# Part of the next layer's input norm moved into the FFN phase of a four-layer hybrid backbone

## The diff under test

The input norm of layers 1 to 3 is no longer a stage of its own. After the FFN's second unit, columns 0 to 1536 are normalised in four ranges; after the third unit, columns 1536 to 2304 in two. Layer 0 keeps its norm. Modulation constants get two copies, the FFN reads its own input from a new `h2T_d`, and the ring for `w_ada` shrinks from three buffers to two, its products now coming one iteration after the load instead of two.

```diff
-                sbt("f_wada", [128, 3, KD, 512], BF16) as wada_h:
+                sbt("f_wada", [128, 2, KD, 512], BF16) as wada_h:
...
                 if t < 12:
-                    T.dma_op("pool", wada[:, t % 3], W["w_ada"][l + 1, :, :, t * 512:(t + 1) * 512], writes=(wadaB[t % 3],))
-                g = t - 2
+                    T.dma_op("pool", wada[:, t % 2], W["w_ada"][l + 1, :, :, t * 512:(t + 1) * 512], writes=(wadaB[t % 2],))
+                g = t - 1
...
-                    T.dma_op("sp", h2u[:, :, pos:pos + sc1 - sc0], hT_d[:, :, sc0:sc1], reads=tuple(TB["h"][i] for i in tis), writes=(h2B,))
+                    T.dma_op("sp", h2u[:, :, pos:pos + sc1 - sc0], h2T_d[:, :, sc0:sc1], reads=tuple(TB["h2"][i] for i in tis), writes=(h2B,))
...
+                if l + 1 < n_layers:
+                    ui = units.index(unit)
+                    if ui == 1:
+                        while ada_t[0] < 13:
+                            ada_tick()
+                        layer_consts(l + 1)
+                        norm_modulate(l + 1, 0, hT_d, TB["h"], rngs=[(0, 256), (256, 768), (768, 1280), (1280, 1536)])
+                    elif ui == 2:
+                        norm_modulate(l + 1, 0, hT_d, TB["h"], rngs=[(1536, 1792), (1792, 2304)])
...
-        layer_consts(l)
-        norm_modulate(l, 0, hT_d, TB["h"])
-        T.barrier()
+        if l == 0:
+            layer_consts(l)
+            norm_modulate(l, 0, hT_d, TB["h"])
+            T.barrier()
```

More of the change, by code:

```diff
@@ L325, in build @@
     mT_d = dscr("mT_d", (128, KD, NT))
+    h2T_d = dscr("h2T_d", (128, KD, NT))
     dbg_x = dscr("dbg_x", (128, KD, NT), F32) if debug else None
-    TB = {nm: [Buf(f"{nm}{i}") for i in range(len(TILES))] for nm in ("h", "att", "yf", "hg", "m")}
+    TB = {nm: [Buf(f"{nm}{i}") for i in range(len(TILES))] for nm in ("h", "att", "yf", "hg", "m", "h2")}
     def sb(name, shape, dt=F32):
@@ L353, in build @@
     silu_c = sb("silu_c", (128, KD, 2), BF16)
-    lay = sb("lay", (128, 6, KD, 2))
-    layB = Buf("lay")
+    lay2 = sb("lay", (128, 2, 6, KD, 2))
+    layB2 = [Buf("lay0"), Buf("lay1")]
     PS = [nc.alloc_psum_tensor(f"ps{i}", [128, 512], F32).ap() for i in range(8)]
@@ L413, in load_w, with norm_modulate @@
         T.dma_op(q, dst, src, writes=(buf,))
-    def norm_modulate(l, which, dst_d, dstB, pre=None, tiles=None):
+    def norm_modulate(l, which, dst_d, dstB, pre=None, tiles=None, rngs=None):
         i_sh, i_gs = (0, 1) if which == 0 else (3, 4)
+        lay, layB = lay2[:, l % 2], layB2[l % 2]
+        if rngs is None:
+            tl_ = list(range(len(TILES))) if tiles is None else list(tiles)
+            rngs = [TILES[ti] for ti in tl_]
+        else:
+            tl_ = list(range(len(rngs)))
+        ovl = lambda t0, t1: [i for i, (a_, b_) in enumerate(TILES) if a_ < t1 and b_ > t0]
         with sbt("nm_sq", [128, 2, 512], BF16) as sq_h, \
@@ L427, in norm_modulate, with stage1 @@
             pend = {}
-            def stage1(ti):
-                t0, t1 = TILES[ti]
+            def stage1(i_):
+                t0, t1 = rngs[i_]
                 w = t1 - t0
+                xb = tuple(XB[i] for i in ovl(t0, t1))
                 pm, pmB = psum("acc")
@@ L436, in stage1 @@
                     T.op("act", lambda e, k=k, b=b: e.activation(out=sq[:, b, :w], in_=xT[:, k, t0:t1], func=AF.Square),
-                         reads=(XB[ti],), writes=(sqB[b],))
+                         reads=xb, writes=(sqB[b],))
                     for d in T._deps((sqB[b], cstB), (pmB,) if k == 0 else ()):
@@ L444, in stage1, with stage2 @@
                     T._record(dep, (sqB[b], cstB), (pmB,))
-                pend[ti] = (pm, pmB)
-            def stage2(ti):
-                t0, t1 = TILES[ti]
+                pend[i_] = (pm, pmB)
+            def stage2(i_):
+                t0, t1 = rngs[i_]
                 w = t1 - t0
-                col = 1 if ti == 0 else 0
-                pm, pmB = pend.pop(ti)
-                rb = ti % 2
+                col = 1 if t0 < C else 0
+                xb = tuple(XB[i] for i in ovl(t0, t1))
+                pm, pmB = pend.pop(i_)
+                rb = i_ % 2
                 T.op("act", lambda e: e.activation(out=rs[:, rb, :w], in_=pm[:, :w], func=AF.Ln, scale=1.0 / D, bias=eps_t[:, 0:1]),
@@ L459, in stage2 @@
                         out=tmp[:, b, :w], in0=xT[:, k, t0:t1], scalar=lay[:, i_gs, k, col:col + 1], in1=rs[:, rb, :w],
-                        op0=ALU.mult, op1=ALU.mult), reads=(XB[ti], layB, rsB[rb]), writes=(tmpB[b],))
+                        op0=ALU.mult, op1=ALU.mult), reads=xb + (layB, rsB[rb]), writes=(tmpB[b],))
                     T.op("act", lambda e, k=k, b=b: e.activation(
@@ L463, in stage2 @@
                         reads=(tmpB[b], layB), writes=(hB[rb],))
-                T.dma_op("sp", dst_d[:, :, t0:t1], hh[:, rb, :, :w], reads=(hB[rb],), writes=(dstB[ti],))
-            tl_ = list(range(len(TILES))) if tiles is None else list(tiles)
+                T.dma_op("sp", dst_d[:, :, t0:t1], hh[:, rb, :, :w], reads=(hB[rb],), writes=tuple(dstB[i] for i in ovl(t0, t1)))
             if pre is not None:
                 pre(tl_[0])
-            stage1(tl_[0])
-            for i_, ti in enumerate(tl_):
-                if i_ + 1 < len(tl_):
+            stage1(0)
+            for i_ in range(len(rngs)):
+                if i_ + 1 < len(rngs):
                     if pre is not None:
                         pre(tl_[i_ + 1])
-                    stage1(tl_[i_ + 1])
-                stage2(ti)
+                    stage1(i_ + 1)
+                stage2(i_)
     def layer_consts(l):
+        lay, layB = lay2[:, l % 2], layB2[l % 2]
         for idx, ch in ((0, 0), (2, 2), (3, 3), (5, 5)):
@@ L976, in pre @@
                     T.mm(pmB, pm[:, :w], [(wout[:, k, oc * 128:(oc + 1) * 128], mt[:, b, k, :w]) for k in range(KD)], reads=(woB, mtB[b]))
-                    T.op("dve", lambda e, pm=pm, oc=oc: e.scalar_tensor_tensor(out=xT[:, oc, t0:t1], in0=pm[:, :w], scalar=lay[:, 2, oc, col:col + 1],
+                    T.op("dve", lambda e, pm=pm, oc=oc: e.scalar_tensor_tensor(out=xT[:, oc, t0:t1], in0=pm[:, :w], scalar=lay2[:, l % 2, 2, oc, col:col + 1],
                                                                            in1=xT[:, oc, t0:t1], op0=ALU.mult, op1=ALU.add),
-                         reads=(pmB, layB, XB[ti]), writes=(XB[ti],))
-            norm_modulate(l, 1, hT_d, TB["h"], pre=pre, tiles=seq2)
+                         reads=(pmB, layB2[l % 2], XB[ti]), writes=(XB[ti],))
+            norm_modulate(l, 1, h2T_d, TB["h2"], pre=pre, tiles=seq2)
         T.barrier()
@@ L995, in ffn @@
                 sbt("f_cu", [128, 2, 2, 768], F32) as cu_h, sbt("f_wd", [128, 2, NJ, 128], BF16) as wd_h, \
-                sbt("f_wada", [128, 3, KD, 512], BF16) as wada_h:
+                sbt("f_wada", [128, 2, KD, 512], BF16) as wada_h:
             a_sb, h2u, wup, cu, wd, wada = a_h.ap(), h2_h.ap(), wup_h.ap(), cu_h.ap(), wd_h.ap(), wada_h.ap()
-            wadaB = [Buf("fwada0"), Buf("fwada1"), Buf("fwada2")]
+            wadaB = [Buf("fwada0"), Buf("fwada1")]
             ada_t = [0]
@@ L1012, in ada_tick @@
                         T.mm(pmB, pm[:, 2 * ff:2 * ff + 2],
-                             [(wada[:, g % 3, k, ff * 128:(ff + 1) * 128], silu_c[:, k, :]) for k in range(KD)],
-                             reads=(wadaB[g % 3], cstB))
+                             [(wada[:, g % 2, k, ff * 128:(ff + 1) * 128], silu_c[:, k, :]) for k in range(KD)],
+                             reads=(wadaB[g % 2], cstB))
                     T.op("dve", lambda e, pm=pm, g=g: e.tensor_tensor(
@@ L1101, in ffn @@
                         T.op("dve", lambda e, pm=pm, oc=oc, a0=a0, a1=a1, col=col: e.scalar_tensor_tensor(
-                            out=xT[:, oc, a0:a1], in0=pm[:, :a1 - a0], scalar=lay[:, 5, oc, col:col + 1], in1=xT[:, oc, a0:a1],
-                            op0=ALU.mult, op1=ALU.add), reads=(pmB, layB) + tuple(XB[i] for i in tis), writes=tuple(XB[i] for i in tis))
+                            out=xT[:, oc, a0:a1], in0=pm[:, :a1 - a0], scalar=lay2[:, l % 2, 5, oc, col:col + 1], in1=xT[:, oc, a0:a1],
+                            op0=ALU.mult, op1=ALU.add), reads=(pmB, layB2[l % 2]) + tuple(XB[i] for i in tis), writes=tuple(XB[i] for i in tis))
+                if l + 1 < n_layers:
[7 more added lines that the diff above has]
+                        norm_modulate(l + 1, 0, hT_d, TB["h"], rngs=[(1536, 1792), (1792, 2304)])
         T.barrier()
```

## The program it belongs to

```python
for l in range(DEPTH):
    mx = split(silu_c @ w_ada[l] + b_ada[l], 6)      # and mc for the context tokens
    hx = modulate(rms_norm(x, norm_mix[l]), mx[0], mx[1])
    y_x = merge(attention(hx), fourier(hx), rglru(hx), gates(hx), w_out[l])
    x = x + mx[2] * y_x
    x = x + mx[5] * conv_ffn(modulate(rms_norm(x, norm_ffn[l]), mx[3], mx[4]), w_up[l], ..., w_down[l])
    # the same for the 256 context tokens
return rms_norm(x, final_norm)
```

## Where the time went without the edit

| | us |
|---|---|
| time, median of 4 runs | 10321.9 (10116.8 to 10410.9) |
| the profiled execution's own time | 10134.2 |
| its span on the slowest core, 7 | 10133.2 |
| TensorE matmul busy | 6930.9 (68%) |
| VectorE busy | 3987.6 (39%) |
| ScalarE busy | 3549.3 (35%) |
| GpSimd busy | 1631.3 (16%) |
| chain that ended last, by engine | TensorE 49%, DMA 22%, VectorE 11%, issue 8%, ScalarE 7% |

### One profiled run, no edit

One profiled execution on the slowest core, in us unless ns is written; L12 is line 12 of the kernel. 1 busy time (PEld: TensorE's weight loads), 2 busy tenths in 40 slices (PEclk: granted clock), 3 DMA queues, 4 the chain that ended last, 5 costly groups with the idle time before them and its releaser, 6 DMA issues.

```text
span 10133.2 us, 119829 instructions; the slowest of 8 cores (9995.0 to 10133.2 us)
## 1 busy us (share of the span) xinstructions
PE 6930.9 (68%) x34860; PEld 3297.7 (33%) x34860; DVE 3987.6 (39%) x5783; ACT 3549.3 (35%) x6340; POOL 1631.3 (16%) x1720
## 2 busy tenths in 40 slices
PE   1886447678588644767858873577785887377797
PEld 0323123354232312335422231234542223123554
DVE  1651421444365152144536515115453541512454
ACT  2571421322357141142336615114233661411333
POOL 0000222122100022212200003221220000321121
PEclk9998668899799867888979986788897987577777
DMA  6103345365300425437430042543743014163444
GB/s 120 34 14 112 80 107 139 79 106 96 79 29 14 120 72 119 128 85 118 89 79 18 25 123 59 129 131 77 119 86 78 16 32 121 49 142 107 98 83 89
DMA packets 767924, 861.82 MB, mean 85 GB/s; under 512 B 60096, under 2 KB 697536, under 8 KB 765760
## 3 DMA queue, kind: packets, MB, share of 16 engines
q0 software_dynamic: 214912, 331.91, 20.9%
q1 hardware_dynamic: 552384, 522.24, 16.8%
HBM read 1094.17 MB, written 91.75 MB: 117 GB/s over the span
## 4 chain that ended last, share of the span: by engine, by line
PE 49%; DMA 22%; DVE 11%; issue 8%; ACT 7%; POOL 2%; SPq 1%; DVEq 0%; ACTq 0%; POOLq 0%
PE ps L123 42%; PE ps L665 6%; DMA f_wd<-w_down 2%; DMA r_h<-hT_d 2%; DVE f_cu L1076 2%; DMA m_wgl<-w_in_gl 2%; DMA m_br<-attT_d 2%; DMA f_wup<-w_up 2%; DMA m_br<-yfT_d 1%; DMA m_br<-hgT_d 1%; DMA m_wo<-w_o_attn 1%; DVE f_cu L1079 1%; DVE a_rd L671 1%; ACT a_e L660 1%; ACT f_cu L1073 1%
## 5 line engine op out<-in xcount | busy, mean ns | idle before, releaser
L123 PE MATMUL ps<-f_h,f_wup 128*128 128x386 bf16 (+4 forms) x9504 | 1515.4, 320 | 360.6 <-DVE f_cu L1079 166.6
L660 ACT ACTIVATE a_e<-ps 128x512 bf16<-128x512 f32 (+1 forms) x2352 | 1187.3, 591 | 530.1 <-PE ps L123 519.5
L123 PEld LDWEIGHTS ps<-f_h,f_wup 128*128 128x128 bf16 x9504 | 931.1, 101 | 932.9 <-issue 501.9
L665 PE MATMUL ps<-a_e,a_v 128*128 128x512 bf16 (+1 forms) x2352 | 908.3, 386 | 88.5 <-DVE a_st L672 58.4
L123 PE MATMUL ps<-m_br,m_wo 128*128 128x512 bf16 (+1 forms) x1824 | 492.2, 397 | 637.7 <-DMA m_br<-hgT_d 251.3
L123 PE MATMUL ps<-f_a,f_wd 128*128 128x384 bf16 (+1 forms) x4752 | 738.6, 322 | 274.4 <-DMA f_wd<-w_down 272.1
L1073 ACT ACTIVATE f_cu<-ps,c_ffn_cb,c_ffn_cw 128x384 f32<-128x384 f32 (+1 forms) x1188 | 653.0, 624 | 744.5 <-PE ps L123 744.1
L123 PE MATMUL ps<-a_q,a_k 96*128 96x512 bf16 (+1 forms) x2352 | 903.6, 389 | 0.0
L123 PE MATMUL ps<-m_h,m_wgl 128*128 128x512 bf16 (+1 forms) x3648 | 898.6, 394 | 0.0
L1076 DVE SCALAR_TENSOR_TENSOR f_cu<-ps,c_ffn_cw,f_cu 128x384 f32<-128x384 f32 (+2 forms) x1188 | 660.1, 556 | 443.7 <-ACT f_cu L1073 418.5
L935 ACT ACTIVATE m_g<-ps 128x512 f32<-128x512 f32 (+1 forms) x456 | 257.0, 564 | 1343.0 <-PE ps L123 1066.1
(11 more groups left out here) (134 smaller groups left out, 7216.6 us busy)
## 6 DMA issues: line engine op xcount, KB each, us to landing
f_wup<-w_up POOLq DMA_DIRECT2D x264, 512.0 KB, 6.0
f_wd<-w_down POOLq DMA_DIRECT2D x96, 704.0 KB, 6.8
m_h<-hT_d SPq DMA_DIRECT2D x64, 1024.0 KB, 6.2
r_h<-hT_d SPq DMA_DIRECT2D x48, 826.0 KB, 5.4
f_wada<-w_ada POOLq DMA_DIRECT2D x36, 1024.0 KB, 21.5
hT_d<-nm_h SPq DMA_DIRECT2D x32, 1024.0 KB, 4.8
f_tl<-dft_lc SPq DMA_DIRECT2D x16, 2048.0 KB, 11.4
f_tl<-dft_ls SPq DMA_DIRECT2D x16, 2048.0 KB, 8.5
```

Source lines behind the costliest of these rows:

```text
L123: ins = pe.matmul(out_ap, lhsT=lt, rhs=rh, start=(i == 0), stop=(i == n - 1))
L660: T.op("act", lambda e, pm=pm, eb=eb, w=w: e.activation(out=Eb[:, eb, :w], in_=pm[:, :w], func=AF.Exp, scale=sc), reads=(pmB,), writes=(EB ...
L665: ins = nc.tensor.matmul(po[:, :w], lhsT=Va[:, kt, pr, vsl], rhs=Eb[:, eb, :w], start=first, stop=lastk)
```

## A guess before measuring

Between layers the norm itself was taken as the bound, at 70 us; splitting it adds 48 us over three layers and the smaller ring some 50, +98 us to some 10410 us. Predicted: 10400 us, range 10210 to 10540 us.

## Timing with the edit

Slower: a run takes 1.2% more time than it did.

The changed kernel took 10229.3 us, median of 7 runs (10168.9 to 10580.0), beside 10366.5 us for the kernel before (10 runs, 10044.8 to 10499.3). In the compared runs the ratio to the kernel before is 1.0124, with a 95% interval of 1.0063 to 1.0184: it is slower by 1.2%, about 125 us of some 10,100 (64 to 186 us). The plain medians point the other way, because in many runs of both kernels one die (four cores) has a lower granted TensorE clock than the other and takes longer for that; the ratio leaves those runs out.

The account below looks back on a forecast made before the run.

Parts of the forecast that it names:

- forecast: 16: Norm between layers: split into 51 us, an 8 us load and 27 us, 86 us where 70 stood, +16 us a layer.
- Program order on TensorE: Norm after the second unit: with two square buffers it starts only when that unit's down-projection ends; 1536 columns cost 51 us.
- The strongest rival: Third up-projection runs under the norm, ring costs nothing: only the last 27 us exposed, saving 129 us, 10193 us; no separate chance.
- Program order on SyncE: Third unit's input load stands behind the norm's last store, so the third up-projection waits for the whole norm; load 8 us.
- 51 + 8 = 59 us: Before the third up-projection: 51 us for the norm of 1536 columns plus 8 us for the third unit's input load.
- The end norm: At the layer's end: the norm's last 768 columns cost 70 us less three tiles, 27 us.
- The ring: w_ada loads in the ticks: two buffers instead of three cost 1 to 2 us a tick, some 50 us over 36 ticks.
- The forecast's mechanism: w_ada ticks: with the product one iteration after its load, fewer bytes are in flight and DMA engines idle between; 1 to 2 us a tick.

## Afterwards

### Why the prediction was right

The forecast was 10400 us with a range of 10210 to 10540, "within 2%" at 82%, and a loss of 98 us. The kernel became slower by a factor of 1.0124 (1.0063 to 1.0184), about 125 us, and the stages of the traces account for 95 us of it. The measured median, 10229 us, lies inside the range, but that is partly luck: it is even below the 10322 us from which the forecast started, since such medians move by more with the clocks of the dies than by the change. The size of the loss is judged by the ratio, by the stages, and by dies (of four cores) that had a granted clock of 0.848 or more: these took 10044 us before and 10121 us after, +77 us. The three figures, +77, +95 and +125 us, all lie within the ratio's interval of 64 to 186 us, and the forecast's +98 us among them.

**The main cause** has two independent parts. The first is that the moved norm hides nothing. It was put behind the second down-projection in every engine's program, and TensorE stood without FFN work for 58.5 us in each of three layers while ScalarE and VectorE normalised 1536 columns. The stretch at the end of the layer, 107 us before, shrank to between 60.5 and 64.5 us on core 7, and the third up-projection grew by 4 us, so the norm costs 17 us a layer more than when it stood in one piece (forecast: 16), +51 us on the mean of four cores. With the old ring put back the same stretches gave +52 us. The second is the smaller ring of buffers for the next layer's modulation weights (w_ada, loaded and multiplied in twelve pieces a layer, the ticks): the stretch with it grew by 14.6 us a layer, +44 us, and when the ring alone was made smaller in the kernel before, that stretch grew by 45 us, while the gap and the end stretch stayed as they were. These two figures stand against four cores of the kernel before; against all eight they are some 51 us.

**Program order on TensorE.** The forecast said that the norm could not start before the down-projection ends, because the norm's sums stand behind it on TensorE and only two squares fit into their buffers. The trace shows just that: ScalarE wrote two squares at 2388.5, before the down-projection, was idle for 69.8 us until TensorE had summed them, and the first sum stands directly behind the last down matmul at 2458.7. The Trainium skill, "PSUM — Partial Sum Buffer", section "Engine vs sequencer instructions", states that matmuls start and complete in program order. The trace agrees: the sums ran behind the down-projection and ahead of the next unit's matmuls, and with that unit's input load issued early its first matmul came 0.2 us behind the last sum in one layer and later in the others, never before it. The test of the forecast's step: with the norm of 1280 columns issued in pieces of two squares between the matmul groups of the third down-projection, the gap of 58 us vanished, that down-projection grew by 13 us, and dies at a clock of 0.852 took 10037 us, level with the 10044 us of the kernel before although the ring's loss was still in. So the work could be hidden and its place in the order was what exposed it. The strongest rival, that the third up-projection runs under the norm, did not occur.

**Program order on SyncE.** The forecast charged 8 us for the next unit's input load, which stands behind the norm's last store on SyncE's queue. The gap is made up as the forecast has it, 51 + 8 = 59 us: from the end of the down-projection (2458.9) to the issue of the load (2509.3) 50.4 us, then 7.8 us for the load and 0.2 us more. TensorE's last sum was done by 2493.6, so it waited 23.7 us for that load. Issuing the load ahead of the norm was worth more than its own 8 us: the gap and the up-projection together fell by 13 us a layer, since TensorE's next matmuls could then run beside the end of the norm's scaling on ScalarE and VectorE.

**The end norm.** Forecast at 27 us for 768 columns; in layer 0 of the trace the down-projection ends at 2741.0 and the last store of the norm is issued near 2766, 25 us later.

**The ring.** The forecast was 1 to 2 us a tick, some 50 us over 36 ticks; measured +44 to +51 us, 1.2 to 1.4 us a tick. The direction had a reason, but the size was an estimate of 36 to 72 us without a working, so that it came out near is in part luck. The forecast's mechanism, fewer bytes in flight and DMA engines that fall idle, shows: on core 7 the ring of three had DMA shares of 0.98, 1.09 and 1.05 in the ticks of the three layers and moved 144, 164 and 155 GB/s, the ring of two 0.96, 0.96 and 0.95 and 139, 140 and 140 GB/s. In layer 0, from which the forecast took its 121 us, this hardly shows; the ticks of the other two layers had taken only 106 and 113 us, and most of the loss is there. A load landed after 13.3 us instead of 23.9, but the product now wants it one iteration later instead of two, and TensorE's waits for it rose from 36.6 to 116.1 us on that core. The Trainium skill, "DMA: Bandwidth & Descriptors", section "Issuing engines are not separate DMA queues", states that transfers started by ScalarE, SyncE or GpSimd all run on the same 16 DMA engines; the shares above are those of the core's 16 engines together, and no run here puts transfers on another queue to test it.

**What the forecast left out.** The third up-projection starts from a standstill and takes 4 us more a layer, 12 us in all. The windows view of its first 6 us and the next 7, core 7, layer 0 (the granted clock is the third number from the end):

```profile
2517.00:2523.00 6.00, 5.68 (x22) 2.87 (x23) 1.23 (x2) 1.35 (x2) 0.00 (x0) 0.62 0.01 3
2523.00:2530.00 7.00, 7.00 (x45) 4.15 (x43) 3.75 (x7) 4.25 (x6) 1.09 (x2) 1.00 0.33 56
```

The granted clock had been 0.98 in the down-projection before and 0.54 in the gap; at the restart it is near the lower of its two levels (1.2 GHz) and then at the upper (2.4 GHz), with 22 matmuls in 6 us against 45 in 7. Matmul by matmul, the first 12 or 13 follow each other at 0.32 us and all later ones at 0.16 us, in each of the three layers of core 7; in the kernel before they follow at 0.16 us from the first. That is 2 us a layer, 6 of the 12 us; where the other 6 us go, the filling of the pipeline behind the up-projection perhaps, was not separated. Of the 125 us of the ratio some 30 are not found in the stages; they lie within its interval.

### What to carry to other kernels

A stage is overlapped by where its instructions stand, not by the engines it uses: appended after a matmul phase it runs after it, and what ran under it here were pieces small enough to fit between the matmul groups, with their operands already made. Look on every queue for what stands behind the moved work, the next stage's loads above all. And price the buffers that are given up to make room: here a third buffer in a ring of loads was worth 44 to 51 us.

### What the runs showed that was not expected

- The landing time of a transfer says little about whether it hurts: in layer 0 w_ada's loads landed in 13.3 us with the ring of two and in 23.9 us with the ring of three, and yet the ring of two is the one that costs 44 us more.
- With the input load issued early, TensorE ran eight matmuls right behind the norm's last sum in one layer and then waited 6.1 us, until ScalarE had read the norm's last sums from PSUM; in the other two layers it waited for this before its first matmul (9.0 us in layer 0). Another wait stood just behind the one taken away.
- After the gap the third up-projection's first 12 or 13 matmuls ran at half their pace, which makes 2 us for each gap.
